# Products of two constants on TensorE during its waits, in a two-layer decoder trunk

## The diff under test

A helper `keep_clock(n, bank)` multiplies two constants, `ones_r` (128 x 128) and `before` (128 x 128, repeated to 512 columns), n times into a bank of PSUM that nobody reads. It is called ahead of waits of TensorE: three times before the first projection's products, before each tile of the first transposes of layer 1, before the rank and table products of the second router, and, in both layers, before the gathered rows, after their first transposes and before the second block of the experts. One wait is added: `router_rounded`, for the two constants.

```diff
@@ -619,6 +619,12 @@
     def _(pe):
         mm = nc.tensor.matmul
 
+        def keep_clock(n, bank=7):
+
+            for _ in range(n):
+                mm(ps[:, bank, :].rearrange("p (a n) -> p a n", n=P), ones_r[:],
+                   before[:].unsqueeze(1).to_broadcast([P, BANK // P, P]), start=True, stop=True)
+
         def granule(d, j, banks, feature_major, n_m, hi, lo, part=slice(0, BANK), ready=None, tile_done=None):
 
 
@@ -662,6 +668,8 @@
 
             for half in range(2):
                 for i in range(TT):
+                    if tag == "mix1" and half == 0:
+                        keep_clock((4, 8, 12, 16)[i])
                     source_ready(pe, tag, i)
                     for k in range(half * CC, (half + 1) * CC):
                         last = nc.tensor.transpose(ps[:, k, i * P:(i + 1) * P], h[:, i, k * P:(k + 1) * P], ident[:])
@@ -676,6 +684,8 @@
 
 
         pe.wait_ge(*have("consts", 9))
+        pe.wait_ge(*have("router_rounded", 2))
+        keep_clock(16)
         pe.wait_ge(*have("vecs_loaded", 16 * 8))
         nc.tensor.transpose(ps[:, 0, 0:NV], vec_in[0:NV, :], ident[0:NV, 0:NV]).then_inc(sem("vecs_in_psum"), 1)
         for m in range(CC):
@@ -685,7 +695,10 @@
         pe.wait_ge(*have("vecs_ready", 2))
 
 
+        keep_clock(14)
         transposes("mix0")
+        pe.wait_ge(*have("split_lo_mix0", 1))
+        keep_clock(7, 0)
         pe.wait_ge(*have("split_lo_mix0", 4))
         granule(first["sb_gate"], 0, 0, True, CC, a_hi, a_lo, ready="split_lo_mix0")
         granule(first["sb_gate"] + 1, 1, 0, True, CC, a_hi, a_lo, ready="split_lo_mix0")
@@ -921,6 +934,8 @@
             if l == 0:
                 mem_keys(1, 1, 0)
 
+            if l:
+                keep_clock(34)
             pe.wait_ge(*have(f"assigned{l}", 1))
             mm(ps[:, small_bank, 0:TT * NE], before[:], e_sum[:].rearrange("p i e -> p (i e)"), start=True, stop=False,
                skip_group_check=True)
@@ -936,6 +951,8 @@
                 pe.wait_ge(*have("kx_ready1", 2))
                 mem_values(1, 0, 0)
 
+            if l:
+                keep_clock(22)
             pe.wait_ge(*have(f"hots{l}", 2))
             for j in range(2 * TT):
                 last = mm(ps[:, small_bank + 1, 0:NB], slot_hot[:, j, :], tok_hot[:, j, :], start=(j == 0),
@@ -986,14 +1003,18 @@
 
             if l == 0:
                 pe.wait_ge(*have("vx_ready1", 1))
+            keep_clock(24)
             pe.wait_ge(*have(f"table_ready{l}", 1))
             pe.wait_ge(*have(f"gathered{l}_0", 16))
             xs_transposes(0)
+            keep_clock(8)
 
             def block_of(i, e, first_pair, last_pair):
 
 
                 b = 2 * i + e
+                if first_pair and e == 1:
+                    keep_clock(9)
                 pe.wait_ge(*have(f"xs_lo{l}", b + 1))
                 if not first_pair:
                     pe.wait_ge(*have(f"hidden{l}", b - 1))
```

## What the kernel has to compute

```python
for i in range(DEPTH):                       # DEPTH = 2
    xn = rmsnorm(h, norm_mix[i])
    h = h + (mixer_ab(xn, ...) if i % 2 == 0 else mixer_c(xn, ...))
    h = h + cross_attn(rmsnorm(h, norm_xa[i]), rmsnorm(mem, mem_norm_g), wq, wk, wv, wo)
    h = h + hier_moe(rmsnorm(h, norm_ffn[i]), ...)
return rmsnorm(h, final_norm_g)

def hier_moe(t, ...):
    lg = t @ wg + bg                         # 4 groups: the best one
    le = t @ we + be                         # 4 experts in a group: the best two
    ...                                      # softmax, top_k, gates (512 x 16)
    h = silu(einsum('td,edf->tef', t, w_gate)) * einsum('td,edf->tef', t, w_up)
    return einsum('tef,efd->td', h * gates[:, :, None], w_down)   # f = 256
```

## Where the time went without the edit

| | us |
|---|---|
| median of three runs | 1265.9 |
| lowest and highest | 1259.5, 1267.19 |
| span of the profiled execution | 1263.4 |

### Profiler output for the unedited kernel

The page is one execution under the profiler, slowest core; times in us unless marked ns, Lnnn a source line. Parts: engine busy times, 40 slices in busy tenths (PEclk is TensorE's granted clock), DMA queues, the critical chain, the costliest instruction groups (busy, mean ns, idle before and its releaser), DMA issues.

```text
span 1263.4 us, 13532 instructions
## 1 busy us (share of the span) xinstructions
PE 1095.8 (87%) x5179; PEld 882.6 (70%) x5179; DVE 781.4 (62%) x878; ACT 548.9 (43%) x585; POOL 220.6 (17%) x145
## 2 busy tenths in 40 slices
PE   2999998988999999689889789999999955998980
PEld 2888885657787689577677568878786844776760
DVE  4359995572534446588788663653534265887875
ACT  4212435443323523367767443231323222776752
POOL 3000000000000004134334410030000032443433
PEclk9999998999999999889999889999999976999995
DMA  9222361001221236589999472312222453999825
GB/s 308 84 100 100 101 200 34 1 1 36 98 73 61 67 101 203 195 285 369 368 357 368 152 264 100 100 66 87 85 79 88 146 180 114 344 370 358 316 82 216
DMA packets 122762, 210.19 MB, mean 166 GB/s; under 512 B 7445, under 2 KB 73113, under 8 KB 122712
## 3 DMA queue, kind: packets, MB, share of 16 engines
q1 hardware_dynamic: 108064, 165.69, 38.4%
q0 software_dynamic: 9600, 25.89, 6.0%
q10 hardware_dynamic: 5048, 17.93, 3.6%
HBM read 194.79 MB, written 23.07 MB: 172 GB/s over the span
## 4 chain that ended last, share of the span: by engine, by line
PE 68%; DMA 12%; DVE 8%; ACT 5%; issue 4%; POOL 3%; SPq 0%; ACTq 0%; DVEq 0%; POOLq 0%
PE ps L642 42%; PE ps L959 7%; DMA xs<-xn_dram,tok_i 5%; PE ps L982 4%; DMA raw<-in_ex_w_down 3%; PE ps L856 2%; ACT w_hi L1114 2%; PE ps L947 2%; POOL w_lo L566 2%; DVE w_lo L1489 2%; DMA y_back<-ys_dram,slot_i 2%; PE ps L835 2%; PE ps L905 1%; DVE a_lo L1547 1%; PE ps L777 1%
## 5 line engine op out<-in xcount | busy, mean ns | idle before, releaser
L1489 DVE TENSOR_TENSOR w_lo<-raw,w_hi 128x2048 fp32r<-128x2048 f32 x144 | 325.0, 2263 | 110.2 <-ACT w_hi L1114 109.9
L1114 ACT ACTIVATE w_hi<-raw 128x2048 fp32r<-128x2048 f32 x144 | 275.1, 1916 | 194.1 <-PE ps L642 177.6
L642 PE MATMUL ps<-w_hi,a_hi 128*128 128x512 f32 x352 | 139.9, 397 | 5.8 <-DVE a_lo L1552 2.9
L642 PE MATMUL ps<-w_lo,a_hi 128*128 128x512 f32 x352 | 138.2, 393 | 0.0
L642 PE MATMUL ps<-w_hi,a_lo 128*128 128x512 f32 x352 | 138.1, 392 | 0.0
L642 PE MATMUL ps<-a_hi,w_hi 128*128 128x512 f32 x320 | 128.0, 400 | 8.3 <-DVE a_lo L1547 8.3
L642 PE MATMUL ps<-a_lo,w_hi 128*128 128x512 f32 x320 | 126.9, 397 | 0.0
L642 PE MATMUL ps<-a_hi,w_lo 128*128 128x512 f32 x320 | 126.5, 395 | 0.0
L959 PE MATMUL ps<-w_hi,xs_hi 128*128 128x512 f32 x256 | 107.4, 420 | 9.9 <-DVE w_lo L1489 5.2
L566 POOL TENSOR_TENSOR w_lo<-raw,w_hi 128x1024 fp32r<-128x1024 f32 x27 | 82.6, 3060 | 181.1 <-ACT w_hi L1114 181.1
L959 PE MATMUL ps<-w_hi,xs_lo 128*128 128x512 f32 x256 | 103.3, 403 | 0.0
(11 more groups left out here) (314 smaller groups left out, 1969.1 us busy)
## 6 DMA issues: line engine op xcount, KB each, us to landing
raw<-in_ex_w_gate SPq DMA_DIRECT2D x59, 512.0 KB, 6.8
raw<-in_ex_w_up SPq DMA_DIRECT2D x59, 512.0 KB, 9.6
raw<-in_ex_w_down SPq DMA_DIRECT2D x27, 1024.0 KB, 10.3
ys_dram<-y_sb ACTq DMA_DIRECT2D x32, 512.0 KB, 6.8
raw<-in_ab_w_in SPq DMA_DIRECT2D x10, 1024.0 KB, 7.1
raw<-in_xa_wk SPq DMA_DIRECT2D x8, 1024.0 KB, 5.0
raw<-in_xa_wv SPq DMA_DIRECT2D x8, 1024.0 KB, 5.3
raw<-in_xa_wq SPq DMA_DIRECT2D x8, 1024.0 KB, 5.0
```

The costliest lines, as they stand in the source:

```text
L642: last = mm(o, lhs, rhs, start=(k == 0 and c == 0), stop=(k == KD - 1 and c == 2))
L1114: A(w_hi[:, hs, :], raw_at(slot), ACT.Copy).then_inc(sem("w_hi_ready"), 1)
L1489: V.tensor_tensor(lo_at(slot)[:, 0:end], raw_at(slot)[:, 0:end], w_hi[:, hs, 0:end].bitcast(fp32), ALU.subtract).then_inc(sem("w_lo_ready" ...
```

## Forecast, written ahead of the run

TensorE's low clock after waits, on the chain of waits, was taken to cost time; savings of 9.0, 1.9, 1, 2.5 and 1 us sum to about 15.4, some three quarters (about 12) reaching the end: 1253.5 us, range 1246 to 1264.

## Measured

New time over old: 0.9924, so faster.

| | before | after |
|---|---|---|
| median, us (12 runs each) | 1267.92 | 1258.11 |
| lowest and highest, us | 1259.5, 1271.19 | 1247.88, 1264.34 |
| span of the profiled execution, us | 1263.4 | 1259.3 |

The ratio is 0.9924 (95% interval 0.9899 to 0.9948): the change makes the kernel about 9.6 us faster, with an interval of 6.6 to 12.8 us. Single executions of one kernel spread over 11.7 us before and 16.5 us after, so one trace against another shows where something changes, and only the timed runs show how much of it reaches the end. The two profiled executions differ by 4.1 us only.

What follows compares the result with a forecast made beforehand.

Steps and rivals of the forecast that it cites:

- The clock falls in the waits and its cost is on the chain: Where TensorE waits for VectorE, rows or weights: it then runs at 1.2 GHz, twelve products taking 4.54 to 5.49 us, not 2.77.
- 4.5 us from two slow groups of products in each layer, and 1 us in the row transposes: Expert openings: first two blocks save about 4.5 us per layer; layer 0's row transposes an estimated 1 us more.
- 2.5 us in the first projection: First projection: ten microseconds at a mean clock of 0.75 lose 2.5 us of work, which the new products would save.
- 1 us from the second router's rank products and between the layers: Second router's rank products and the transposes between the layers: an estimated 1 us saved together.
- The products fit into the waits, with half a microsecond to spare: Second router and expert stage: 22 products take 5.1 us against a 6.29 us wait, 24 take 5.5 against 6.03.
- Three quarters of the sum reach the end, as the expert loop's DMA takes back the rest: Expert loop, DMA engines nearly full: some three quarters of about 15.4 us, about 12 us, reaches the end.
- Slower, if the clock is down when the products begin: Expert stages and router waits: new products start at the low clock, time about 1280 us; slower by over 1% 0.06.
- The price of 14 us: Two layers and both router waits: 24 products take 11 us against 6.03, 22 take 10 against 6.29, losing some 14 us.

## Review

### Why the time came out near the forecast, and which terms were wrong

The cause of the gain: at the opening of each layer's expert stage TensorE came out of a wait at its lower clock, and its first products were what everything else waited for. With products of two constants in the wait the clock stays up. The opening, from the first row transposes to the first down product, falls from a mean of 23.8 us (five traces, layer 0) and from 24.4 us (four traces, layer 1) to 20.0 us, 3.8 and 4.4 us; in the second router and the wait for the rows another 0.8 to 1.6 us is saved. That makes about 9 to 10 us, by the traces. The whole change measured 9.6 us (6.6 to 12.8), and the change with its first steps left out 9.9 us (5.2 to 14.4). Layer 1's part alone gave 5.2 us (1.5 to 8.9); layer 0's alone 2.8 us (from 6.5 faster to 0.9 slower).

Point by point, the prediction said 1253.5 us, 12.4 us below the median it knew:

- *The clock falls in the waits and its cost is on the chain.* Right for the expert stages. The first twelve gate and up products of the two layers took 4.54 and 5.49 us before and 3.02 and 3.03 after; the granted clock in layer 1's opening rose from 0.50 (1044 to 1056 us) and 0.74 (1056 to 1068 us) to 1.00. The Trainium skill, "TensorE: Matmul & The Clock Gate", in its Part 1, says that the throttled state is the default and that activity releases it. The traces agree: 24 products that began with the clock down took 8.55 us and left it up, and 24 that began with it up took 5.70.
- *4.5 us from two slow groups of products in each layer, and 1 us in the row transposes: 5.5 us by opening.* Mis-sized: 3.8 and 4.4 us. Two things were missed. Once the products are fast, VectorE's splitting of the weights ends the opening: two splits of 5.51 us together stand on the chain where the second slow group of products stood, and the first down product waits for VectorE. And the one trace of before stood at the upper end for layer 0: its opening took 24.64 us there and 24.59 and 24.63 in two other runs of the same instructions, but 22.20 and 23.13 in two more. The Trainium skill, "TensorE: Matmul & The Clock Gate", in its Part 1, also says that the number of slow products at a kernel's start varies from run to run; layer 0's opening varied likewise, by 2.4 us, though it lies in the middle of a kernel.
- *2.5 us in the first projection.* This step failed. With the products of the first steps alone the kernel's ratio was 1.0002 (0.9979 to 1.0024). As 2.5 us would be 0.998, just inside this interval, the traces decide. The seven products ahead of the projection begin after 3.92 us of idling, in which by the code all eight banks of PSUM hold transposes that are still to be read; they themselves run at the lower clock (0.50 granted) and take 3.35 us. They end after the data are ready: VectorE's eight splits run from 27.1 to 32.5 us with and without the change, and the fourth, for which the projection waits, ends at an estimated 29.8 us, halfway. The projection's products begin at 31.05 us, 1.2 us later than before, and are fast after the first few. Most of the slow time has moved from the kernel's own products into those that were to prevent it: the end of the projection came 0.14 us earlier in the trace of the whole change and 1.1 us earlier with the first steps alone, while six traces without these products lie 1.3 us apart. The prediction held this danger against the waits of the second router and the expert stages only.
- *1 us from the second router's rank products and between the layers.* With the products between the layers alone the ratio was 1.0006 (0.9983 to 1.0030), which can't tell half a microsecond from nothing. The transposes there do halve, but what ends that wait is the gathered rows, and only four short transposes, 1.13 us, follow on the chain. The second router's part is in the 0.8 to 1.6 us of above, together with the table's products.
- *The products fit into the waits, with half a microsecond to spare.* Right where the clock was up: the 24 took 5.70 us and ended 0.29 us before the rows. Where it had fallen they did not fit: with the router's products left out the 24 took 8.55 us, and the transposes came 2.2 us late. Nor did they always fit with the router's products there: with layer 1's new products alone the 24 came after 1.16 us of idling and eight short products, took 7.32 us and were on the chain.
- *Three quarters of the sum reach the end, as the expert loop's DMA takes back the rest.* The sum was reduced for a reason that no run bears out. What the openings and the second router save in the traces, 9 to 10 us, is what the timed runs measured. From the first to the last down product the mean over the traces is 1.9 us longer with the new products in layer 0 and 0.6 us shorter in layer 1, where single traces of the same instructions lie 3 to 7 us apart, so no loss in the loops is seen. The larger part of what is missing never arose: most of the 2.5 us of the first steps, up to 1 us between the layers, 1.1 and 1.7 us in the two openings, some 5 to 6 us of 15.4. The reduction took off some 3 us for another reason and so made up for half of that: that the forecast time came so near is luck in this part. The intervals of the single parts (3 to 4 us either way) leave room for a loss in the loops of some 2 us.
- *Slower, if the clock is down when the products begin.* The condition was met with the router's products left out of layer 1, and the outcome was 0.9961 (0.9927 to 0.9995), faster. The clock rises while the 24 run, so they cost 8.55 us and not the 11 us that one slow rate gives, and the fast opening behind them pays 4.4 us where they overrun by 2.2. The price of 14 us was also short by its own rule: twice 5 us for the 24 and 4 us for the 22 leave out the 34 products ahead of the rank products.

### What to carry to other kernels

Filling a wait with products that nobody uses paid here where the products after the wait are the ones everything waits for, and most where the filling starts while the clock is still up and ends just before the wait does. Started late, it moves slow time into the filler and may overrun; at the first projection that left nothing that the timed runs could tell from zero, while in layer 1 it still left 2.3 of 5.9 us in the trace. Size it from the rows at both rates, and find out which engine is next in line: here VectorE's splits stood on the chain of every opening of 20.0 us. Take the cost of a low clock from several traces, not one, as the same instructions met it for different times.

### What the runs showed of the hardware

At the start of this program the recorded clock does not tell the rate. In the changed kernel's trace the stretch from 4 to 11 us has a granted clock of 1.00, but its 16 products took 6.31 us, 0.39 us each, where the same product later takes 5.70 / 24 = 0.24 us; with the first steps alone the same 16 took 5.26 us. The durations are what to read there:

```profile
4.00:11.00 7.00, 6.31 (x16) 4.71 (x16) 0.33 (x2) 4.87 (x6) 6.09 (x9) 1.00 1.03 333
```
